# A two-block transformer step in split fp32r: GpSimd's order in the state-space stage, the order of a slab's products, and the last MLP block

**Trace summary.** The page is one execution under the profiler, slowest core; times in us unless marked ns, Lnnn a source line. Parts: engine busy times, 40 slices in busy tenths (PEclk is TensorE's granted clock), DMA queues, the critical chain, the costliest instruction groups (busy, mean ns, idle before and its releaser), DMA issues.

```text
span 3069.9 us, 42907 instructions
## 1 busy us (share of the span) xinstructions
PE 3010.7 (98%) x14639; PEld 2492.9 (81%) x14639; DVE 2006.5 (65%) x2655; ACT 1398.2 (46%) x1765; POOL 313.3 (10%) x288
## 2 busy tenths in 40 slices
PE   8999999999999999999999999999999999999997
PEld 7888778888888888887888888888788888888886
DVE  5755776656666677767578677775555666656665
ACT  6444344444444444445555543333545444444443
POOL 0003750000000000000000153332000000000000
PEclk9999999999999999999999999999999999999999
DMA  6554333256555555553565433332565655565554
GB/s 219 178 188 158 128 128 124 99 202 214 190 190 184 187 178 191 196 188 129 192 226 174 170 119 116 116 117 95 192 230 193 193 186 190 183 194 190 186 183 137
DMA packets 145714, 525.93 MB, mean 171 GB/s; under 512 B 16416, under 2 KB 17184, under 8 KB 144864
## 3 DMA queue, kind: packets, MB, share of 16 engines
q1 hardware_dynamic: 140416, 504.25, 49.6%
q0 software_dynamic: 1600, 12.04, 1.1%
q10 hardware_dynamic: 3616, 8.52, 0.8%
HBM read 516.36 MB, written 8.39 MB: 171 GB/s over the span
## 4 chain that ended last, share of the span: by engine, by line
PE 65%; issue 25%; DVE 4%; POOL 3%; ACT 1%; DMA 1%; DVEq 0%; POOLq 0%; SPq 0%; ACTq 0%
PE bank L1981 19%; PE bank L1983 19%; PE bank L1982 19%; DVE w_lo L1232 1%; PE bank L2074 1%; PE bank L2377 1%; PE bank L2369 1%; PE bank L2006 1%; ACT w_hi L720 1%; POOL qk_rs L554 1%; PE bank L2231 0%; PE bank L2205 0%; DMA w_raw<-weights 0%; POOL xs L571 0%; POOL qkv L564 0%
## 5 line engine op out<-in xcount | busy, mean ns | idle before, releaser
L1232 DVE TENSOR_TENSOR w_lo<-w_raw,w_hi 128x1024 fp32r<-128x1024 f32 x952 | 1195.3, 1266 | 816.9 <-ACT w_hi L720 815.9
L720 ACT CAST w_hi<-w_raw 128x1024 fp32r<-128x1024 f32 x952 | 999.0, 1052 | 1395.5 <-PE bank L1983 1370.6
L1981 PE MATMUL bank<-w_hi,a_hi 128*128 128x512 f32 x2816 | 1121.1, 398 | 3.0 <-DVE a_lo L1238 2.7
L1983 PE MATMUL bank<-w_hi,a_lo 128*128 128x512 f32 x2816 | 1100.3, 391 | 0.0
L1982 PE MATMUL bank<-w_lo,a_hi 128*128 128x512 f32 x2816 | 1099.1, 390 | 0.0
L1981 PEld LDWEIGHTS bank<-w_hi,a_hi 128*128 128x128 f32 x2816 | 530.4, 188 | 116.6 <-issue 12.2
L1983 PEld LDWEIGHTS bank<-w_hi,a_lo 128*128 128x128 f32 x2816 | 530.1, 188 | 113.4
L1982 PEld LDWEIGHTS bank<-w_lo,a_hi 128*128 128x128 f32 x2816 | 531.0, 189 | 106.6 <-issue 1.9
L1981 PE MATMUL bank<-w_hi,m_hi 128*128 128x512 f32 x512 | 199.9, 390 | 5.1 <-DVE m_lo L1927 5.1
L1983 PE MATMUL bank<-w_hi,m_lo 128*128 128x512 f32 x512 | 199.8, 390 | 0.0
L1982 PE MATMUL bank<-w_lo,m_hi 128*128 128x512 f32 x512 | 199.7, 390 | 0.0
(11 more groups left out here) (385 smaller groups left out, 2543.8 us busy)
## 6 DMA issues: line engine op xcount, KB each, us to landing
w_raw<-weights SPq DMA_DIRECT2D x952, 512.0 KB, 4.1
gate<-gate_st ACTq DMA_DIRECT2D x8, 512.0 KB, 3.3
h<-gate ACTq DMA_DIRECT2D x8, 512.0 KB, 5.0
gain<-gains POOLq DMA_DIRECT2D x3, 1024.0 KB, 6.9
h<-x_tok SPq DMA_DIRECT2D x4, 512.0 KB, 10.2
w_proj_sb<-w_proj POOLq DMA_DIRECT2D x1, 2048.0 KB, 10.2
h_rest<-h POOLq DMA_DIRECT2D x1, 2048.0 KB, 13.1
h<-h_rest POOLq DMA_DIRECT2D x1, 2048.0 KB, 10.2
```

The costliest lines, as they stand in the source:

```text
L720: nc.scalar.copy(w_hi[:, s, :], w_raw[:, s, :]).then_inc(hi_ready, 1)
L1232: V.tensor_tensor(w_lo[:, s, :], w_raw[:, s, :], w_hi[:, s, :].bitcast(F32), ALU.subtract).then_inc(lo_ready, 1)
L1981: T.matmul(psum[t][:], left_hi[:, ts], wh, start=first, stop=False)
L1983: last = T.matmul(psum[t][:], left_lo[:, ts], wh, start=False, stop=final)
```

**Old kernel.**

| what | value |
|---|---|
| time, median of 3 runs | 3073.25 us (3068.32 to 3074.68) |
| the profiled execution's own time | 3071.67 us |
| its span in the profile | 3069.9 us |
| mean granted TensorE clock | 0.995 |
| TensorE busy | 3010.7 us, 98% |
| VectorE, ScalarE, GpSimd busy | 65%, 46%, 10% |
| mean of a 512-column matmul (L1981, L1982, L1983) | 398, 390, 391 ns |

**Reference program.**

```python
# first block: state-space branch beside attention
y = _ssd(xs_h, dt, a_neg, bm, cm)          # 4 groups of 8 heads, 2 chunks of 128 tokens
qh = _rmsnorm(q.reshape(b, s, ATT_HEADS, ATT_HEAD_DIM), q_norm_g[i])
qh = _partial_rope(qh, cos, sin)
...
# end of the second block
h = rms_norm(x, g_mlp[l])
x = x + jnp.square(jax.nn.relu(h @ w_mlp_up[l])) @ w_mlp_down[l]   # 2048 -> 8192 -> 2048
return rms_norm(x, g_final)
```

**Patch.** Three parts. GpSimd issues both mask products of a group before either tile's q scaling. In `slab`, TensorE runs the eight products that read w_hi first, after a wait for w_hi alone, then waits for w_lo and runs the four that read it. The end of the kernel is written out: the last block's activation and split go by halves of its channels, TensorE starts on the first half; its last quad runs token tile by token tile; squares, mean, root, gains, scaling and stores follow by token tile.

```diff
--- before.py
+++ after.py
@@ -502,11 +502,14 @@
                 load(q, q)
-            for c, (done, count) in enumerate(((out_scaled, 1), (out_scaled, 2), (normed, NORMED[G_POST] + DC), (normed, NORMED[G_POST] + DC + 1))):
+            sp_.wait_ge(out_scaled, DC)
+            sp_.dma_start(out[0], xn_m[:, 0]).then_inc(stored, 16)
+            for c in range(DC // 2, DC):
                 cols = slice(c * NC, (c + 1) * NC)
-                sp_.wait_ge(done, count)
-                sp_.dma_start(out[:, :, cols].rearrange("t p n -> p t n"), xn_m[:, :, cols]).then_inc(stored, 16)
-            sp_.wait_ge(stored, (1 + 2 * DC + DC) * 16)
+                sp_.wait_ge(normed, NORMED[G_POST] + 2 * DC + c - DC // 2)
+                sp_.dma_start(out[1, :, cols], xn_m[:, 1, cols]).then_inc(stored, 16)
+            sp_.wait_ge(stored, (1 + 2 * DC + 2 + DC // 2) * 16)
         @block.gpsimd
         def _(pool):
@@ -602,6 +605,7 @@
                     nc.gpsimd.tensor_tensor(ssm_w, ssm_w, cb, ALU.mult).then_inc(seg_w, 1)
                     if t == 0:
                         qk_root(g)
+                for t in range(TT):
                     qk_norm(g, t)
             pool.wait_ge(y_squared, TT * GROUPS)
             inverse_root(ssm_rs[:].rearrange("p t g -> p (t g)"), ssm_ss[:].rearrange("p t g -> p (t g)"),
@@ -708,7 +712,9 @@
             pool.dma_start(h[:], h_rest).then_inc(h_moved, 16)
             norm_root(N_MLP)
             load_gain(G_OUT)
-            norm_root(N_OUT)
+            for t in range(TT):
+                pool.wait_ge(rstd_ready, 2 * (N_OUT + t) + 1)
+                nc.gpsimd.tensor_tensor(rstd[:, N_OUT, t:t + 1], rstd[:, N_OUT, t:t + 1], neg_half[:, 0:1], ALU.pow).then_inc(rstd_ready, 1)
         @block.scalar
         def _(act):
             def split(q, s0=0, s1=QUAD, first=False):
@@ -1207,18 +1213,42 @@
                 mlp_evac(q, 2)
                 split(q + 3)
                 split(q + 4)
-            mlp_relu(N_FF2 - 1)
-            split(N_QUADS - 1)
-            for n in range(DC):
-                squares_of_h(xn_m, U_MLP + 2 * (N_FF2 - 1) + 1 - n % 2, n)
-            act.wait_ge(normed, NORMED[G_POST] + DC - 1)
-            root_of(N_OUT)
+            act.wait_ge(ff_t, N_FF + N_FF2)
+            j = N_FF2 - 1
+            for b in range(2):
+                half = slice(2 * b, 2 * b + 2)
+                nc.scalar.activation(m_relu[:, half].rearrange("p k s -> p (k s)"), bank[6 + b][:], ACT.Relu).then_inc(ff_silu, 1)
+                act.wait_ge(ff_silu, N_FF + 2 * j + b + 1)
+                nc.scalar.activation(m_hi[:, half], m_relu[:, half], ACT.Square).then_inc(ff_hi, 1)
+            def end_squares(t, n):
+                act.wait_ge(pair_free[n % 2], 2 * (U_MLP + 2 * j + 2 - n % 2) + 2 * (n // 2) + t + 1)
+                cols = slice(n * NC, (n + 1) * NC)
+                nc.scalar.activation(xn_m[:, t, cols], h[:, t, cols], ACT.Square, accum_out=stat[:, t, n:n + 1]).then_inc(stat_ready, 1)
+            def out_chunk(t, c):
+                cols = slice(c * NC, (c + 1) * NC)
+                nc.scalar.activation(xn_m[:, t, cols], h[:, t, cols], ACT.Copy, scale=rstd[:, N_OUT, t:t + 1]).then_inc(out_scaled, 1)
+            split(N_QUADS - 1, 0, 2)
+            for t in range(TT):
+                end_squares(t, 0)
+            split(N_QUADS - 1, 2, 4)
+            for t in range(TT):
+                end_squares(t, 1)
+            end_squares(0, 2)
+            end_squares(0, 3)
+            act.wait_ge(normed, NORMED[G_POST] + 6)
+            act.wait_ge(rstd_ready, 2 * (N_OUT + 1))
+            for c in range(DC):
+                out_chunk(0, c)
+            end_squares(1, 2)
+            end_squares(1, 3)
+            act.wait_ge(rstd_ready, 2 * (N_OUT + 2))
             for c in range(DC // 2):
-                cols = slice(c * NC, (c + 1) * NC)
-                for t in range(TT):
-                    last = nc.scalar.activation(xn_m[:, t, cols], h[:, t, cols], ACT.Copy, scale=rstd[:, N_OUT, t:t + 1])
-                last.then_inc(out_scaled, 1)
+                out_chunk(1, c)
+            act.wait_ge(out_scaled, DC + DC // 2)
+            act.dma_start(out[1, :, 0:D // 2], xn_m[:, 1, 0:D // 2]).then_inc(stored, 16)
         @block.vector
         def _(dve):
@@ -1926,16 +1956,9 @@
                     dve.wait_ge(ff_hi, N_FF + 2 * j + b + 1)
                     V.tensor_tensor(m_lo[:, half], m_act[:, half], m_hi[:, half].bitcast(F32), ALU.subtract).then_inc(ff_lo, 1)
-            def mlp_down(q, quads, last=False):
-                for n in range(D // NC):
-                    if n // 2 < quads:
-                        split(q + 1 + n // 2, 2 * (n % 2), 2 * (n % 2) + 2)
-                    if last and n:
-                        dve.wait_ge(gain_loaded, 16 * (G_OUT + 1))
-                        dve.wait_ge(stat_ready, TT * DC * 6 + TT * n)
-                        cols = slice((n - 1) * NC, n * NC)
-                        V.tensor_tensor(h[:, :, cols], h[:, :, cols], gain[:, cols].unsqueeze(1).to_broadcast([P, TT, NC]),
-                                        ALU.mult).then_inc(normed, 1)
+            def mlp_down(q, chunks=range(D // NC)):
+                for n in chunks:
+                    split(q + 1 + n // 2, 2 * (n % 2), 2 * (n % 2) + 2)
                     dve.wait_ge(slab_done, QUAD * q + 2 * (n + 1))
                     add_to_h(n % 2, slice(n * NC, (n + 1) * NC))
@@ -1943,25 +1966,64 @@
             split(q + 2)
             root_of(N_MLP)
             mlp_evac(q, 0)
-            with dve.Fori(0, N_FF2 - 1) as j:
+            def mlp_up(j):
                 q = Q_MLP + 2 + 4 * j
                 mlp_gated(j)
                 split(q + 1)
                 split(q + 2)
                 mlp_evac(q, 2)
-                mlp_down(q + 2, 2)
-            mlp_gated(N_FF2 - 1)
-            mlp_down(N_QUADS - 2, 1, last=True)
-            mean_square(N_OUT)
-            root_of(N_OUT)
+            with dve.Fori(0, N_FF2 - 2) as j:
+                mlp_up(j)
+                mlp_down(Q_MLP + 4 + 4 * j)
+            mlp_up(N_FF2 - 2)
+            mlp_down(N_QUADS - 4, range(D // NC - 1))
+            j = N_FF2 - 1
+            for b in range(2):
+                half = slice(2 * b, 2 * b + 2)
+                dve.wait_ge(ff_silu, N_FF + 2 * j + b + 1)
+                V.tensor_tensor(m_act[:, half].rearrange("p k s -> p (k s)"), m_relu[:, half].rearrange("p k s -> p (k s)"),
+                                bank[6 + b][:], ALU.mult).then_inc(ff_mul, 1)
+                dve.wait_ge(ff_mul, N_FF + 2 * j + b + 1)
+                dve.wait_ge(ff_hi, N_FF + 2 * j + b + 1)
+                V.tensor_tensor(m_lo[:, half], m_act[:, half], m_hi[:, half].bitcast(F32), ALU.subtract).then_inc(ff_lo, 1)
+            mlp_down(N_QUADS - 4, range(D // NC - 1, D // NC))
+            def out_gain(t, n):
+                dve.wait_ge(stat_ready, TT * DC * N_OUT + (2 * n + t if n < 2 else 2 + 2 * t + n) + 1)
+                cols = slice(n * NC, (n + 1) * NC)
+                V.tensor_tensor(h[:, t, cols], h[:, t, cols], gain[:, cols], ALU.mult).then_inc(normed, 1)
+            def end_mean_square(t):
+                dve.wait_ge(stat_ready, TT * DC * N_OUT + 6 + 2 * t)
+                step(V.tensor_reduce(mean[:, t:t + 1], stat[:, t], AX.X, ALU.add))
+                V.tensor_scalar(rstd[:, N_OUT, t:t + 1], mean[:, t:t + 1], 1.0 / D, EPS, ALU.mult, ALU.add).then_inc(rstd_ready, 1)
+            dve.wait_ge(gain_loaded, 16 * (G_OUT + 1))
+            for n in range(2):
+                split(N_QUADS - 1, 2 * n, 2 * n + 2)
+                dve.wait_ge(slab_done, QUAD * (N_QUADS - 2) + 2 * (n + 1))
+                add_to_h(n, slice(n * NC, (n + 1) * NC))
+                for t in range(TT):
+                    out_gain(t, n)
+            for t in range(TT):
+                for n in range(2, DC):
+                    dve.wait_ge(slab_done, QUAD * (N_QUADS - 1 + t) + 2 * (n - 1))
+                    col = slice(n * NC, (n + 1) * NC)
+                    V.tensor_tensor(h[:, t, col], h[:, t, col], pair[n % 2][t][:], ALU.add).then_inc(pair_free[n % 2], 1)
+                    if n == 2:
+                        out_gain(t, n)
+                end_mean_square(t)
+                if t == 0:
+                    out_gain(t, DC - 1)
+            dve.wait_ge(rstd_ready, 2 * (N_OUT + 2))
             for c in range(DC // 2, DC):
                 cols = slice(c * NC, (c + 1) * NC)
-                for t in range(TT):
-                    if c < DC - 1:
-                        last = V.tensor_scalar(xn_m[:, t, cols], h[:, t, cols], rstd[:, N_OUT, t:t + 1], None, ALU.mult)
-                    else:
-                        last = V.scalar_tensor_tensor(xn_m[:, t, cols], h[:, t, cols], rstd[:, N_OUT, t:t + 1], gain[:, cols], ALU.mult, ALU.mult)
+                if c < DC - 1:
+                    last = V.tensor_scalar(xn_m[:, 1, cols], h[:, 1, cols], rstd[:, N_OUT, 1:2], None, ALU.mult)
```

(39 more changed lines are left out.)

**Effect.** Change in run time: -0.15%.

Measured over 20 runs each, the kernel takes 3068.23 us after the change (3064.53 to 3070.65) and 3073.36 us before (3068.32 to 3076.77). The ratio is 0.9985, with a 95% interval from 0.9978 to 0.9991: 5.1 us less by the medians, a small gain, clear of noise. The forecast was 3065.5 us.

The account below looks back on a forecast made before the run. TensorE was taken to bound the kernel nearly everywhere, with gains only in idle stretches and the tail. 3.5 + 0 + 2.9 + 1 + 0.6 = 8.0 us off 3073.25 gave 3065.3, said as 3065.5 us; range 3058 to 3072.

Parts of the forecast that it names:

- The new end: Last block and tail: shorter wait for m_lo 2.9 us, clock 1 us, tail 0.6 us; together 4.5 us won.
- The likeliest outcome by the forecast: Whole kernel: faster by over 0.2%, chance 0.60.
- the middle one: Whole kernel: time within 0.2% of before, chance 0.29.
- GpSimd's order: State-space stage: with both mask products first, 3.5 us of TensorE's 6.3 us waiting is won, the rest comes back.
- High part first: Slabs: TensorE waits only 0.2 us in all for w_lo, so the 12 matmuls keep their spacing; 0 won.
- The forecast's way to 3079 us: 952 slabs: extra wait or changed operand order adds some 15 ns each, costing 14 us; slower by over 0.2%, chance 0.11.
- The wait for m_lo: Last block: TensorE starts on the first half of the channels; the wait falls from 5.1 to about 2.2 us, 2.9 won.
- 1 us of clock: Last block: six matmuls behind the wait took twice their usual time; the shorter wait spares 1 us of the extra 1.3.
- The tail: Behind the last matmul: earlier output saves 2 us, less about 1 us bank-pair wait and second tile's queueing; 0.6 us won.

**Why the prediction held, and which of its steps did not.**

**The main cause.** The gain comes from the new end of the kernel: the last MLP block's activation by halves of its channels, so that TensorE starts sooner, and its last quad, the final norm and the stores by token tile. With that part alone the kernel took 0.9977 of the time before (0.9968 to 0.9986), and the whole change 0.9985 (0.9978 to 0.9991). The profiles agree: from the last block's transpositions to the end it is 41.7 us before and 36.2 after, 5.5 us less. Of these, 2.85 us lie ahead of the last block's down product and 2.49 behind its last matmul. The medians of the whole change differ by 5.1 us.

The predicted 3065.5 us was 2.7 us below the measured 3068.23. It forecast 8.0 us of gain, of which 3.5 were put down to a part that gives none. The new end had 4.5 us of the sum and gave 5.5, so part of the nearness is luck: two misses of opposite sign. The likeliest outcome by the forecast, faster by over 0.2% (0.60), did not come; the measured 0.15% (0.09 to 0.22) lies in the middle one (0.29).

**GpSimd's order: predicted 3.5 us won; the step that failed.** In each of four groups of the state-space stage GpSimd now makes both mask products, one for each token tile, before it scales q and k. The forecast took the second mask product as ready in time, and let part of TensorE's 6.3 us of waiting come back as a wait for the next group's first product. It came back in full, and elsewhere: 4.4 us for another GpSimd product and 2.6 us for VectorE's gated output. With this order alone the stage from the first mask product to the copy of k took 163.86 us against 163.89, and the kernel 1.0009 of the time before (1.0000 to 1.0018), which leaves no room for 3.5 us won. It may have cost something: all 11 of its runs took 3072.6 us or more, and 16 of 27 runs of the kernel before less. Two things took the gain:

- In the first group VectorE's gated output shares a buffer with the products of the q scaling and waits for the first tile's scaled q. The scaling is now behind the second mask product. VectorE's timeline before and after, with the idle time in brackets:

```profile
297.80 0.69 DVE L1480 TENSOR_TENSOR stage<-bank,stage 128x512 f32<-128x512 f32 x1 [3.92 <-POOL qkv L574]
```

```profile
301.87 0.69 DVE L1510 TENSOR_TENSOR stage<-bank,stage 128x512 f32<-128x512 f32 x1 [8.00 <-POOL qkv L577]
```

  It starts 4.1 us later, and TensorE, which needs the bank that it reads, now waits 2.6 us for it. The Trainium skill, PSUM — Partial Sum Buffer, section Engine vs sequencer instructions, says that the queues of ScalarE, VectorE and GpSimd are strictly first in, first out; the traces agree, since GpSimd idles 1.8 to 6.6 us for a tile's exponentials ahead of the second product with q's scaling, which could run, behind it.
- In the later groups the idle time pushes all of GpSimd's work back, and the product for the next group's state comes late: two waits of 2.2 us.

The forecast saw the idle time and the full engine, but asked only after the next first product, not after the other readers of what GpSimd makes. GpSimd's load is the cause of the old waits: with one product of the q scaling left out and the old order, TensorE waits for no mask product at all and the stage takes 150.3 us instead of 163.9. With the same product left out and the new order it takes 151.6 us. So lightening the engine won 13.6 us in the stage in the old order (9.6 against the shortest stage seen there, 159.9 us) and 12.3 in the new, and reordering it nothing.

**High part first: predicted 0.** TensorE runs the eight matmuls of a slab that read w_hi before it waits for w_lo. No effect was measured, as forecast: alone it took 1.0003 of the time before (0.9993 to 1.0012). The forecast's way to 3079 us, a slab that gets some 15 ns longer by the wait inside it, falls too: twelve matmuls still take 2.72 us, as in this part of TensorE's timeline after the change, from one slab's first matmul to the next one's:

```profile
3038.21 0.39 PE L2039 MATMUL bank<-w_hi,m_hi 128*128 128x512 f32 x1
...
3040.02 1.07 PE L2044 MATMUL bank<-w_lo,m_hi 128*128 128x512 f32 x4
3040.93 0.39 PE L2039 MATMUL bank<-w_hi,m_hi 128*128 128x512 f32 x1
```

**The wait for m_lo: predicted 2.9 us won, and 1 us of clock.** TensorE waits at the last block for m_lo, the low part of its activation. The stretch from the transpositions to the first matmul behind them fell from 6.15 to 3.30 us, 2.85 us. Before, the wait of 5.1 us was followed by a granted clock of 0.50, the lower of its two levels (1.2 GHz), between 3034 and 3037 us. After, the clock is 1.00 (2.4 GHz) between 3035 and 3038 us, and the matmuls behind the shorter wait are 0.23 us apart. With the halves alone the following 96 matmuls took 21.65 instead of 23.03 us, 1.38 us. Those halves by themselves measured 0.9986 of the time before (0.9977 to 0.9995); in the profile they give 4.3 of the 5.5 us of the new end. Step and size held, with 0.4 us more from the clock than forecast.

**The tail: predicted 0.6 us, measured 1.3; the term that was sized too low.** The forecast counted 2 us saved behind the last matmul, less the waits that working by token tiles brings. The wait for a bank pair came (0.93 us, forecast 1), and so did the queueing of the second token tile behind ScalarE's scaling of the first (VectorE idle 3.12 us at 3059.8). What was too small is the end. The last store is issued 6.0 us after the last matmul (3064.22 - 3058.25) instead of 7.3 (3064.7 - 3057.36), since only one tile's norm and half of the scaling are left; and it lands in 3.6 us instead of 4.8. That fits what stands before it: three stores of 512 KB then, issued from 3062.5 us on, and two of 256 KB now, as the 1 MB of the first tile, issued at 3059.15 us, landed in 3.9 us, before the others were issued. The stores to land took, before and after:

```profile
L508 SPq DMA_DIRECT2D out<-xn_m x4: 388/460/1005, 3062.5 to 3064.7; - x4
...
DMA to landing us min/median/max: 2.9/3.5/4.8
```

```profile
L511 SPq DMA_DIRECT2D out<-xn_m x2: 332/338/343, 3063.4 to 3064.0; - x2
...
L1251 ACTq DMA_DIRECT2D out<-xn_m x1: 367/367/367, 3064.2 to 3064.2; - x1
...
DMA to landing us min/median/max: 2.6/2.7/3.6
```

The last matmul to the end fell by 2.5 us, the matmuls took 1.25 us longer, and 1.3 us net is what the token tiles bring beyond the halves. The Trainium skill, DMA: Bandwidth & Descriptors, section Anatomy of one DMA — SWDGE (gpsimd) path, fits about 2.0 us plus bytes over 436 GB/s to a transfer of another path than this one; for 256 KB that gives an estimate of 2.6 us, and the two 256 KB stores here landed in 2.6 to 2.7 us. For 512 KB and 1 MB the same estimate gives 3.2 and 4.4 us; here those stores took 3.6 and 3.9, and the measurement decides.

**What stays open.** Between the state-space stage and the last block the full change lost 2.46 us in the profiles, where nothing but the slab order differs. The same stretch, from the copy of k to the transpositions, took 2580.7 to 2584.5 us in the six profiles with the old slab order, and 2584.1 us with the new slab order alone, so the spread between profiles is enough to explain it; a cost of the slab order is neither shown nor ruled out. The size of the whole gain is uncertain too: in three sets of runs the same kernel before had medians of 3073.4, 3070.3 and 3069.1 us, and fastest run against fastest run (3068.32 and 3064.53 us) the change wins 3.8 us. The intervals of the three parts (0.9977, 1.0009, 1.0003) are too wide to say how far their sum departs from the whole.

**What to carry to other kernels.**

When TensorE waits for an engine that is nearly full, changing which of its results comes first moves the wait to another reader; look up every reader of what is put back, buffers shared across stages among them, or take work off the engine. At the end of a kernel the last dependent chain is worth cutting into pieces that start early: halves of the channels gave 4.3 us there, token tiles 1.3 more. A gain of a few microseconds in a kernel of 3 ms is read from stretches between matching instructions, not from the span.

**What the runs showed of the hardware.**

In every profile the granted clock falls to its lower level (0.5, 1.2 GHz) for a few microseconds behind some of TensorE's short idle stretches, and where it does so differs from run to run with the same code. Before the change there are five such stretches, at 337, 443, 1436, 1764 and 3034 us; after it seven, at 303, 385, 443, 1436, 1593, 1767 and 2156 us. Two of them beside the same code before, first before and then after the change. Timeline rows, with TensorE's idle time ahead in the bracket, and windows, in which the granted clock is the PEclk column, last but two:

```profile
1592.08 1.09 PE L2082 MATMUL bank<-ident_sb,s_act 128*128 128x128 f32 x8 [1.39 <-ACT s_act L1045]
...
1593.00:1597.00 4.00, 4.00 (x20) 3.30 (x19) 3.65 (x5) 2.92 (x4) 0.00 (x0) 1.00 0.86 280
...
2153.80 1.97 PE L2507 MATMUL bank<-ident_sb,qkv 128*128 128x128 f32 x16 [0.92 <-DVE fr_lo L1870]
```

```profile
1593.11 1.79 PE L2143 MATMUL bank<-ident_sb,s_act 128*128 128x128 f32 x8 [2.07 <-ACT s_act L1051]
...
1593.00:1597.00 4.00, 3.89 (x14) 3.44 (x15) 4.00 (x6) 2.92 (x4) 0.00 (x0) 0.57 0.69 201
...
2156.53 3.61 PE L2568 MATMUL bank<-ident_sb,qkv 128*128 128x128 f32 x16 [0.92 <-DVE fr_lo L1900]
...
2156.50:2160.00 3.50, 3.47 (x16) 3.27 (x16) 1.38 (x2) 1.76 (x3) 0.00 (x0) 0.51 0.02 5
```

The sixteen transpositions follow the same 0.92 us of idle time in both, and take 1.97 us in one and 3.61 us in the other. At 1593 us the idle time ahead is 1.4 us in one and 2.1 in the other.

Such stretches go with a change of the state-space stage as well. With the last block's activation by halves and all else as before, the same code took 159.9 us from the first mask product to the copy of k (283.05 to 442.99), and 163.9 in three other profiles with the old GpSimd order. In the short one the lower clock came from 322 to 326 us, in the three others from 337 or 338 to 344 or 345, and TensorE waited 3.7 us for mask products instead of 6.3. The clock at 337 to 344 us, in the kernel before and in that with the halves:

```profile
337.00:344.00 7.00, 6.81 (x24) 6.14 (x25) 4.28 (x5) 0.00 (x0) 6.76 (x11) 0.52 0.22 75
```

```profile
337.00:344.00 7.00, 7.00 (x40) 6.06 (x40) 5.67 (x6) 1.76 (x2) 6.76 (x9) 1.00 0.45 152
```

These 4 us are about the size of the whole gain. They may be part of why 20 runs of the kernel before spread over 8 us; that is not shown, since each kernel has only one profile.
